# Decoder layer: x handed over turned, in place of sixteen transposes on TensorE

### Which function is being tuned?

```python
def rms_norm(x, g):
    y = x * lax.rsqrt(jnp.mean(x * x, axis=-1, keepdims=True) + NORM_EPS)
    return y * g

h = rms_norm(x, attn_norm_g[l])      # x: (1, 256, 1024) float32
proj = h @ w_in[l]                   # w_in: (1024, 1952)
q_lat, kv_lat, k_pe, mq, mk, mv = jnp.split(proj, IN_SPLITS, axis=-1)
# two attentions (MLA, MoBA), w_out, residual, then top-1 group / top-2 expert MoE
```

### Which lines change?

The host program lays out a second copy of x, transposed, with the gain in front of it: 128 rows of 8 + 8 x 256 numbers. It is loaded in three pieces straight into the place of actT: the gain and k = 0, then k = 1 to 3 (both issued by ScalarE), then k = 4 to 7 (issued by SyncE behind w_in piece 1). DVE multiplies each k in place by its gain. The sixteen transposes, their evictions and the separate load of the gain go. x itself, still needed for the mean square and the residual, is loaded behind w_in pieces 3 and 4 in place of ahead of pieces 0 and 1. The waits of the projection follow: one count of actT_ready for each k, and the identity is waited for only ahead of the first transposes that are left.

```diff
-        actT = sb("actT", [P, KT, S])
+        turned_x = sb("turned_x", [P, KT + KT * S])
+        gx = turned_x[:, 0:KT]
+        actT = turned_x[:, KT:].rearrange("p (k n) -> p k n", k=KT)
...
+        turned_in = [sem(f"turned_in{n}") for n in range(3)]
+        TURNED_K = (0, 1, 4, KT)
...
+        def load_turned(eng, n):
+            lo, hi = TURNED_K[n] * S + (KT if n else 0), KT + TURNED_K[n + 1] * S
+            eng.dma_start(turned_x[:, lo:hi], a["turned_x"][:, lo:hi]).then_inc(turned_in[n], 16)
...
             for k in range(KT):
-                if k < NT:
-                    sp.dma_start(x_sb[:, k, :], a["x"][0, k * P:(k + 1) * P, :]).then_inc(x_in[k], 16)
                 sp.dma_start(w_in[:, k, 0:early], w[:, k, 0:early]).then_inc(win_in[k], 16)
+                if k == 1:
+                    load_turned(sp, 2)
+                if k in (3, 4):
+                    sp.dma_start(x_sb[:, k - 3, :], a["x"][0, (k - 3) * P:(k - 2) * P, :]).then_inc(x_in[k - 3], 16)
...
         def _(act):
             step = Steps(act, "act_step")
+            load_turned(act, 0)
+            load_turned(act, 1)
             act.dma_start(ident, a["consts"][:, CI:CI + P]).then_inc(s["ident_in"], 16)
-            act.dma_start(gx[:, :], a["attn_norm_g"][0].rearrange("(p k) -> p k", k=KT)).then_inc(s["gx_in"], 16)
...
             keep_busy(7, 7)
-            pe_.wait_ge(s["ident_in"], 16)
-            def input_turns(t):
-                pe_.wait_ge(x_in[t], 16)
-                for hf in range(2):
-                    for k in range(4):
-                        ins = pe_.transpose(B[2 * t + hf][:, k * P:(k + 1) * P],
-                                            x_sb[:, t, :].rearrange("p (n k) -> p k n", k=KT)[:, 4 * hf + k, :], ident)
-                    ins.then_inc(s["xT_done"], 1)
...
             def project_early(k, t):
                 if t == 0:
                     pe_.wait_ge(win_in[k], 16)
-                for k0, value in ACT_T[t]:
-                    if k == k0:
-                        pe_.wait_ge(s["actT_ready"], value)
+                    pe_.wait_ge(s["actT_ready"], k + 1)
...
-            input_turns(0)
-            project_early(0, 0)
-            input_turns(1)
-            project_early(1, 0)
-            project_early(0, 1)
-            project_early(1, 1)
-            for k in range(2, KT):
+            for k in range(KT):
                 for t in range(NT):
                     project_early(k, t)
...
+            pe_.wait_ge(s["ident_in"], 16)
             pe_.wait_ge(s["latn_ready"], 1)
...
-            dve.wait_ge(s["gx_in"], 16)
-            dve.wait_ge(s["xT_done"], 1)
-            for k in (0, 2):
-                dve.tensor_tensor(actT[:, k:k + 2, 0:P], B[0][:, k * P:(k + 2) * P].rearrange("p (k n) -> p k n", k=2),
-                                  gx[:, k:k + 2].unsqueeze(2).to_broadcast([P, 2, P]), ALU.mult).then_inc(s["actT_ready"], 1)
-            for n in range(1, 4):
-                turned(n, gx, n, "xT_done", n // 2, 4 * (n % 2), "actT_ready")
+            for n in range(3):
+                dve.wait_ge(turned_in[n], 16)
+                for k in range(TURNED_K[n], TURNED_K[n + 1]):
+                    dve.tensor_scalar(actT[:, k, :], actT[:, k, :], gx[:, k:k + 1], None, ALU.mult).then_inc(s["actT_ready"], 1)
...
+    arrays["turned_x"] = np.concatenate([arrays["attn_norm_g"].reshape(P, KT), np.ascontiguousarray(arrays["x"][0].T).reshape(P, KT * S)], 1)
```

More of the change, by code:

```diff
@@ L97, in layer @@
         xn = sb("xn", [P, NT, KT, P])
-        actT = sb("actT", [P, KT, S])
-        hn = actT[:, :, :].rearrange("p k n -> p (k n)").rearrange("p (t k n) -> p t k n", t=NT, k=KT)
+        turned_x = sb("turned_x", [P, KT + KT * S])
+        gx = turned_x[:, 0:KT]
+        actT = turned_x[:, KT:].rearrange("p (k n) -> p k n", k=KT)
+        hn = turned_x[:, KT:].rearrange("p (t k n) -> p t k n", t=NT, k=KT)
         const = sb("const", [P, CONST_W])
@@ L152, in layer @@
         w_r = rope_flat[:, 0:KT * (NG + NE)].rearrange("p (k n) -> p k n", k=KT)
-        gx = sb("gx", [P, KT])
         gf = sb("gf", [P, KT])
@@ L236, in layer @@
         names = """const_in ident_in rope_in lat_gains_in late_gains_in wup_in wout_in wr_in setup pool_const tables
-            gx_in x_rt rx_ready xT_done actT_ready proj_done raw_ready lat_rt latn_ready latT_done latT_ready
+            x_rt rx_ready actT_ready proj_done raw_ready lat_rt latn_ready latT_done latT_ready
             lift_done raw2_ready mv_ready sq_done red_done rt_done swap_done heads_ready headT_done headT_act headT_dve
@@ L830, in _ @@
             keep_busy(7, 7)
-            pe_.wait_ge(s["ident_in"], 16)
-            def input_turns(t):
-                pe_.wait_ge(x_in[t], 16)
-                for hf in range(2):
-                    for k in range(4):
-                        ins = pe_.transpose(B[2 * t + hf][:, k * P:(k + 1) * P],
-                                            x_sb[:, t, :].rearrange("p (n k) -> p k n", k=KT)[:, 4 * hf + k, :], ident)
-                    ins.then_inc(s["xT_done"], 1)
             col = [0, C0, C0 + 512, C0 + 1024, IN_W]
-            ACT_T = (((0, 1), (2, 2), (4, 3)), ((0, 4), (4, 5)))
             def project_early(k, t):
```

### What did one profiled run look like?

How to read it: one execution, slowest core, us unless ns; L and a number is a source line. 1 busy time by engine, 2 the same in 40 slices (tenths; PEclk the granted TensorE clock), 3 DMA queues, 4 the chain that set the end, 5 groups by cost and what they waited for, 6 DMA issues and landing times.

```text
span 340.8 us, 6289 instructions
## 1 busy us (share of the span) xinstructions
PE 324.7 (95%) x2344; PEld 186.0 (55%) x2344; DVE 151.5 (44%) x457; ACT 107.4 (32%) x287; POOL 53.1 (16%) x97
## 2 busy tenths in 40 slices
PE   8999999998999999999999999999999799789992
PEld 7544445455754547747557555574575275535451
DVE  1100855978973267645344244433453151421321
ACT  4004437267651116223132231321422231220211
POOL 0060965544651100000000000400000000000000
PEclk9999999999999999999999999999999799979997
DMA  8899940019999968389999979999999999999973
GB/s 300 331 401 414 403 178 2 1 33 427 397 422 316 419 287 303 130 314 419 422 423 424 426 283 424 427 416 422 421 419 424 419 425 417 426 417 418 407 292 128
DMA packets 23164, 117.41 MB, mean 345 GB/s; under 512 B 5728, under 2 KB 6240, under 8 KB 11616
## 3 DMA queue, kind: packets, MB, share of 16 engines
q1 hardware_dynamic: 22560, 116.28, 84.1%
q10 hardware_dynamic: 576, 0.74, 0.6%
HBM read 115.97 MB, written 1.05 MB: 343 GB/s over the span
## 4 chain that ended last, share of the span: by engine, by line
PE 67%; DMA 12%; DVE 6%; SPq 4%; ACT 4%; issue 2%; POOL 2%; DVEq 0%; ACTq 0%; POOLq 0%
DMA ring<-in_w_up 12%; PE bank L1151 12%; PE bank L981 8%; PE bank L1081 7%; PE bank L853 7%; PE bank L1161 6%; PE bank L1181 6%; PE bank L1192 5%; SPq L474 4%; PE bank L827 2%; PE bank L894 2%; PE bank L943 2%; ACT zone L696 2%; PE bank L971 1%; PE bank L955 1%
## 5 line engine op out<-in xcount | busy, mean ns | idle before, releaser
L1151 PE MATMUL bank<-ring,x_sb 128*32 128x512 f32 x320 | 41.0, 632 | 4.8 <-DMA ring<-in_w_up 4.8
L1632 DVE COPY zone<-bank 32x256 f32<-32x256 f32 x56 | 23.3, 416 | 47.4 <-PE bank L1181 47.0
L1161 PEld LDWEIGHTS bank<-const,zone 128*128 128x128 f32 x256 | 31.5, 191 | 10.6 <-ACT zone L765 5.5
L765 ACT COPY zone<-bank 128x512 f32<-128x512 f32 x28 | 16.4, 586 | 56.4 <-PE bank L1151 46.7
L1161 PE MATMUL bank<-const,zone 128*128 128x32 f32 x256 | 33.1, 273 | 0.5 <-ACT zone L765 0.3
L1081 PE MATMUL bank<-zone,actT 128*128 128x128 f32 x256 | 32.4, 280 | 0.1
L1081 PEld LDWEIGHTS bank<-zone,actT 128*128 128x128 f32 x256 | 29.7, 192 | 3.6 <-issue 2.5
L981 PE MATMUL bank<-ring,actT 128*128 128x512 f32 x64 | 28.6, 595 | 0.0
L870 PE MATMUL bank<-ring,actT 128*128 128x512 f32 x64 | 28.5, 592 | 0.0
L756 ACT COPY zone<-bank 32x256 f32<-32x256 f32 x56 | 20.5, 366 | 24.4 <-PE bank L1181 24.0
L853 PE MATMUL bank<-ring,actT 128*128 128x416 f32 (+1 forms) x64 | 25.3, 553 | 0.0
(11 more groups left out here) (236 smaller groups left out, 410.9 us busy)
## 6 DMA issues: line engine op xcount, KB each, us to landing
ring<-in_w_down SPq DMA_DIRECT2D x25, 1024.0 KB, 14.9
ring<-in_w_gate SPq DMA_DIRECT2D x23, 1024.0 KB, 13.5
ring<-in_w_up SPq DMA_DIRECT2D x23, 1024.0 KB, 13.6
ring<-in_w_in SPq DMA_DIRECT2D x8, 512.0 KB, 11.7
ring<-in_w_out SPq DMA_DIRECT2D x2, 2048.0 KB, 19.9
ring<-in_w_in SPq DMA_DIRECT2D x8, 464.0 KB, 8.1
extra<-in_w_gate SPq DMA_DIRECT2D x2, 1024.0 KB, 13.9
extra<-in_w_up SPq DMA_DIRECT2D x2, 1024.0 KB, 14.6
```

The costliest lines, as they stand in the source:

```text
L765: act.copy(u_sb.rearrange("p (g j n) -> p g j n", g=2, j=2), B[5][:, :].rearrange("p (g n j) -> p g j n", g=2, j=2)).then_inc(s["u_ready"], 1)
L1151: ins = pe_.matmul(B[5][C * j:C * j + C, :].rearrange("p (g n) -> p g n", g=2), x[:, k, C * i:C * i + C], weights[:, k, :, :], start=(k < ...
L1161: ins = pe_.matmul(B[6][:, C * c:C * c + C], u_sb[:, P * c:P * c + P], const[:, CS:CS + C], start=True, stop=True)
L1632: ins = dve.tensor_copy(y_sb[C * i:C * i + C, 256 * q:256 * q + 256], B[7][C * q:C * q + C, 0:256])
```

### What were the times without the change?

| | before |
|---|---|
| measured, median of 3 (us) | 343.3 (343.04 to 343.75) |
| the profiled execution's own time (us) | 342.69 |
| its span in the trace (us) | 340.8 |
| PE busy | 324.7 us, 95% |
| DVE busy | 151.5 us, 44% |
| ACT busy | 107.4 us, 32% |
| HBM read | 115.97 MB |
| chain that ended last | PE 67%, DMA 12%, DVE 6% |

### What did the forecast say?

TensorE was taken to bound the kernel where the change acts. An earlier projection start gains 1.9 us, slow pace gives back 0.6 us, net 1.3 us: 342.0 us, range 341.2 to 343.9.

### Did it help?

The kernel needs nearly the same time, 0.49% less.

The changed kernel takes 342.84 us, median of 20 executions (340.95 to 344.1), against 343.78 us (342.9 to 346.45). The ratio is 0.9951, 95% interval 0.9931 to 0.9971: faster by half a per cent, some 1.7 us. The plain medians alone would give 0.997, some 0.9 us. Five of the twenty executions of the kernel before lie between 345.06 and 346.45 us, where none of the changed kernel's is above 344.1 us; none of those five was profiled, so how much of the 1.7 us comes from them stays open. The profiled execution took 341.13 us.

What follows compares the result with a forecast made beforehand.

Steps and rivals of the forecast that it cites:

- Faster by over 0.2%: Whole kernel: chance 0.55, against 0.25 for within 0.2% and 0.20 for slower.
- TensorE's chain of transposes sets the start: Before the projection: all sixteen transposes leave TensorE, 1.78 and 0.89 us on the path; everything behind hangs on the projection's end.
- The second megabyte costs nothing: Loads: the added 1 MB delays later loads by 2.6 us, but queues stand empty from 50 to 70 us.
- The first piece of the projection's weights (464 KB of w_in) lands at 5.3 us: Start of projection: 404 KB more than the 4.32 us landing, 1.0 us at 407 GB/s, gives 5.3 us.
- the gain at full pace: Start of projection: 7.2 us before less 5.3 us after, 1.9 us.
- The projection starts in TensorE's slow stretch: First projection passes: TensorE idle from 4.42 to about 5.3 us, then slow to 6.4 us, gives back 0.6 us.
- the net of 1.3 us: Whole kernel: 1.9 us gained at full pace, less 0.6 us given back in the slow stretch.
- The strongest reason named against the change: Start of projection: idle microsecond puts full pace off to about 10 us, 2.3 us lost, end 343.7 us; no own chance.

### Why was the prediction right in its outcome, and wrong in two steps?

The main cause of the outcome: sixteen transposes (2.7 us of TensorE) left the path ahead of the input projection, and a wait for the first piece of the turned x came in their place, so the projection began at 5.69 us where it had begun in effect, counted back from the pace of its last sixty passes, at 7.22 us. ScalarE's first eviction, its first copy of the projection out of PSUM, moved from 29.99 to 28.52 us, and the span from 340.8 to 339.3 us. Putting equal idle work back on TensorE, with the new loads kept, moved that eviction back to 29.80 us. In the one profiled execution in which TensorE then starts the projection at half pace, the eviction came at 30.41 us and this gain is lost. Faster by over 0.2% was the likeliest forecast, 342.0 us in a range of 341.2 to 343.9; 342.84 us was measured against 343.78 us, ratio 0.9951: 0.9 us less by the medians, 1.7 us by the ratio.

- *TensorE's chain of transposes sets the start, and what comes off it arrives at the end.* Right: 1.47 us at the first eviction, 1.49 us at 180 us, 1.5 us in the span. Two of the seven profiled executions of the changed kernel and its variants, one with the idle work put back and one with two more warm-up products, lost about 1 us more behind 260 us, for a reason that no run shows.
- *The second megabyte costs nothing, since the queues stand empty later.* Right: 117.01 MB were read in place of 115.97, and from 50 to 70 us the queues still moved only 5 GB/s, as the added bytes fitted in ahead of that. x itself came later (ScalarE squares its halves at 13.2 and 15.6 us in place of 4.3 and 7.5), but the first eviction, which needs the result, is at 28.52 us.
- *The first piece of the projection's weights (464 KB of w_in) lands at 5.3 us and sets the start.* The wrong term by 0.4 us, and the wrong wait. That piece landed first, 4.3 us after its issue at 0.71 us, at about 5.0 us. The first piece of the turned x landed at 5.16 us and then needed 0.36 us of scaling and 0.14 us to TensorE; the wait for it was named, but the sum had no term for the scaling. The projection began at 5.69 us, and the gain at full pace is 7.22 - 5.69 = 1.5 us, not 1.9. The direction of the estimate, that bytes ahead of the first product set its start, was borne out: with x loaded ahead of the weights again the start was at 7.43 us, released by that piece of w_in, and the kernel took 345.14 us, ratio 1.0036.
- *The projection starts in TensorE's slow stretch, at half pace to about 6.4 us, which gives back 0.6 us.* This step failed. The first projection pass of the changed kernel ran at full pace (passes every 0.35 and 0.43 us) in two of three profiled executions (341.13 and 341.4 us) and at half pace (every 0.69 and 0.85 us) until about 9.5 us in the third (343.34 us), which put its first eviction at 30.41 us. The price is nothing or 1.9 us and in no profile the 0.6 us of the sum. That the net of 1.3 us came out between the 0.9 and 1.7 us measured is luck: a gain put too high by 0.4 us and a price that no profiled execution paid partly cancel.
- *The strongest reason named against the change: TensorE's idle stretch ahead of the projection puts full pace off to about 10 us, and the kernel ends at 343.7 us.* It is no other outcome of the change but a part of it: the execution at 343.34 us is that case, at half pace until about 9.5 us. The mechanism was named and its price (2.3 us, against 1.9 measured) nearly so; what was missed is that it comes and goes from one execution to the next. With nine in place of seven warm-up products, idle work of TensorE ahead of the projection, the idle stretch fell from 1.3 to 0.4 us: the kernel took 341.6 us, nine of twelve executions below 341.8; with none it took 343.45 us, none below 342.9. That filling the stretch is what helps rests on these times, and the intervals of the ratios overlap (0.9897 to 0.9959 with nine, 0.9931 to 0.9971 with seven); the one profile with nine cannot show an execution rescued from half pace. How large a share of the changed kernel's executions is hit is open: thirteen of twenty lie above 342.4 us, but one execution with nine products lost about 1 us near its end and not at its start.

The Trainium skill, page "TensorE: Matmul & The Clock Gate", Part 1: The HAM clock gate, says that the array's clock is either halved or full, and that it follows how busy the array has been. The traces agree with two levels, a factor of two apart: passes that follow each other every 0.35 and 0.43 us, or every 0.69 and 0.85 us, as at 2.4 and 1.2 GHz. That TensorE's work before counts, the kernel without warm-up products bears out, with its first eviction at 30.34 us in place of 28.52 us and no execution below 342.95 us; the execution at 343.34 us, which had its warm-up and still evicted at 30.41 us, shows that this much work does not always do.

### What carries over to other kernels?

Taking work off the engine that sets the start is worth what it saves less the wait that shows behind it: look for the next load in line, its scaling included, and for the bytes ahead of it on every queue. Where such a change leaves TensorE idle while it still earns its pace, it is worth trying harmless products up to the expected start (341.6 us with nine against 342.84 us with seven here, with intervals that overlap), and looking at more than one execution: a single profile can show either pace. A chain that moves by the same 1.5 us at the first eviction, in the middle and at the end says that what lies behind hangs on that start.

### What did the runs show of the hardware?

An idle stretch of 1.2 to 1.3 us on TensorE, behind 3.36 us of warm-up products, left the following passes at full pace in two executions and at half pace for about 4 us in a third, with the same program and starts that agree within 0.04 us. The granted clock in the windows reads 1.00 in all of them, so in these traces the pace must be read from the spacing of the passes and not from that column:

```profile
7.00:8.00 1.00, 1.00 (x2) 1.00 1.04 413
```

```profile
7.00:8.00 1.00, 1.00 (x4) 1.00 1.05 415
```

These are TensorE's windows from 7 to 8 us (length, busy and passes, clock, DMA share, GB/s), the execution of 343.34 us first, then that of 341.13 us: two passes against four in the same microsecond, at the same granted clock.

A load of 132 KB, first on its queue, took 4.44 us from issue to landing while 464 KB of weights and 384 KB more were under way beside it; half of x, four times as large, had been in place at 4.32 us in the kernel before. The size of a first piece was not what set its landing here; what did was not tried apart.
